# Eleven constant tables asked for by ScalarE's queue instead of the sync queue

## What was changed

The loop that asks for the eleven tables is taken out of the sync engine's program and put into ScalarE's, just ahead of ScalarE's wait for them. The sync engine's first transfer is then X. Nothing else is altered.

```diff
@@ block.sync
-        for dst, src in ((CT, "cT"), (MODB, "mod_b"), (NGAIN, "gains"), (ID, "ident"), (CQ, "mask"),
-                         (RGP, "rg_par"), (H0, "rg_h0"), (KVB, "kv_b"), (EA, "pick_head"), (BM, "req_rows"), (MQ, "pick_q")):
-            sp.dma_start(dst[:], I[src]).then_inc(S["consts"], 16)
...
@@ block.scalar
+        for dst, src in ((CT, "cT"), (MODB, "mod_b"), (NGAIN, "gains"), (ID, "ident"), (CQ, "mask"),
+                         (RGP, "rg_par"), (H0, "rg_h0"), (KVB, "kv_b"), (EA, "pick_head"), (BM, "req_rows"), (MQ, "pick_q")):
+            act.dma_start(dst[:], I[src]).then_inc(S["consts"], 16)
         act.wait_ge(S["consts"], 16 * N_CONSTS)
         act.wait_ge(S["filled"], 3)
         act.activation(SG[:], CT[:], ACT.Sigmoid).then_inc(S["sigmoid"], 1)
```

## The program it belongs to

```
mod = silu(c) @ mod_w[l] + mod_b[l]            # shift, scale, gate
sh1, sc1, g1, sh2, sc2, g2 = split(mod, 6)
hn  = x * rsqrt(mean(x*x) + EPS) * gain * (1 + sc1) + sh1
out = rglru_block(hn)   (layer 0)   |   forgetting_attention(hn)   (layer 1)
x   = x + (1 + g1) * out
x   = x + (1 + g2) * conv_ffn(modnorm(x, sh2, sc2))
```

## The kernel as it stood

| what | value |
|---|---|
| time, median of 3 runs | 3156.83 us (3156.17 to 3159.67) |
| the profiled execution's span | 3155.4 us |
| TensorE busy over the span | 3008.5 us (95%) |
| VectorE, GpSimd, ScalarE busy | 1391.4, 1134.5, 871.4 us |
| constants, issue to landing | 1.6 to 2.0 us each, 24 to 64 KB for eight of them |
| X, issue to landing | 13.4 us, 4360 KB |
| modulation slices of the opening, issue to landing | 13.2 us median, 512 KB each, 16 of them |
| TensorE begins the sums over channels | 30.65 us |
| TensorE begins the first projection | 49.45 us |

### Its profile

One profiled execution on the slowest core, in us unless ns is written; L12 is line 12 of the kernel. 1 busy time (PEld: TensorE's weight loads), 2 busy tenths in 40 slices (PEclk: granted clock), 3 DMA queues, 4 the chain that ended last, 5 costly groups with the idle time before them and its releaser, 6 DMA issues.

```text
span 3155.4 us, 48936 instructions
## 1 busy us (share of the span) xinstructions
PE 3008.5 (95%) x19238; PEld 2815.9 (89%) x19238; DVE 1391.4 (44%) x2014; ACT 871.4 (28%) x1464; POOL 1134.5 (36%) x567
## 2 busy tenths in 40 slices
PE   6999999899999999998999899989899999999996
PEld 4878789899999999998999767648899999999996
DVE  6454672543434444445103266542543444344345
ACT  3233440341212212123212155541341312122122
POOL 1322236333333333333333255533333333333331
PEclk8999999999999999999999899999999999999998
DMA  6666222111111111111534464683111111111111
GB/s 224 248 217 237 76 93 67 53 40 47 40 46 43 43 47 40 47 41 40 180 127 179 134 139 104 175 332 125 42 45 47 40 47 40 47 40 47 41 45 69
DMA packets 100217, 294.60 MB, mean 93 GB/s; under 512 B 15008, under 2 KB 16416, under 8 KB 99856
## 3 DMA queue, kind: packets, MB, share of 16 engines
q1 hardware_dynamic: 86368, 243.53, 23.4%
q10 hardware_dynamic: 13744, 49.61, 4.5%
HBM read 253.00 MB, written 40.10 MB: 93 GB/s over the span
## 4 chain that ended last, share of the span: by engine, by line
PE 41%; issue 31%; POOL 10%; DMA 1%; DVE 1%; ACT 1%; SPq 0%; POOLq 0%; DVEq 0%; ACTq 0%
PE PS L666 33%; POOL WH L602 6%; POOL WL L605 4%; PE PS L975 2%; PE PS L958 2%; PE PS L942 1%; PE PS L943 1%; DMA WRAW<-in_wstream 1%; ACT PX L1403 1%; DMA KB<-in_cache_k 0%; PE PS L989 0%; DVE X L2033 0%; PE PS L1021 0%; DMA Q<-logs 0%; PE PS L944 0%
## 5 line engine op out<-in xcount | busy, mean ns | idle before, releaser
L602 POOL TENSOR_TENSOR WH<-WRAW,ZERO 128x1024 fp32r<-128x1024 f32 x212 | 415.5, 1960 | 1780.3 <-ACTq L1108 1262.5
L666 PE MATMUL PS<-HH,WH 128*128 128x342 f32 (+1 forms) x3120 | 693.0, 330 | 8.6 <-ACT YG L1196 3.1
L666 PE MATMUL PS<-HL,WH 128*128 128x342 f32 (+1 forms) x3120 | 692.5, 330 | 0.0
L666 PE MATMUL PS<-HH,WL 128*128 128x342 f32 (+1 forms) x3120 | 690.7, 330 | 0.0
L666 PEld LDWEIGHTS PS<-HH,WH 128*128 128x128 f32 x3120 | 551.9, 189 | 17.3 <-issue 13.9
L605 POOL TENSOR_TENSOR WL<-WRAW,WH 128x1024 fp32r<-128x1024 f32 x212 | 551.8, 2603 | 16.6
L666 PEld LDWEIGHTS PS<-HH,WL 128*128 128x128 f32 x3120 | 554.5, 189 | 1.6
L666 PEld LDWEIGHTS PS<-HL,WH 128*128 128x128 f32 x3120 | 555.2, 189 | 0.2
L1801 DVE SCALAR_TENSOR_TENSOR FC<-FU,FCW,FC 128x1026 f32<-128x1026 f32 x96 | 238.1, 2480 | 574.4 <-ACT FC L1255 574.4
L666 PE MATMUL PS<-AH,WH 128*128 128x342 f32 (+1 forms) x1152 | 257.4, 332 | 6.8 <-DVE AL L1819 4.9
L666 PE MATMUL PS<-AH,WL 128*128 128x342 f32 (+1 forms) x1152 | 255.8, 330 | 0.0
(11 more groups left out here) (263 smaller groups left out, 3576.6 us busy)
## 6 DMA issues: line engine op xcount, KB each, us to landing
WRAW<-in_wstream SPq DMA_DIRECT2D x212, 512.0 KB, 3.4
MS<-in_mod_w SPq DMA_DIRECT2D x96, 512.0 KB, 7.0
KB<-in_cache_k SPq DMA_DIRECT2D x32, 512.0 KB, 9.0
VB<-in_cache_v SPq DMA_DIRECT2D x32, 512.0 KB, 7.8
K<-k_split SPq DMA_DIRECT2D x48, 256.0 KB
Q<-q_split SPq DMA_DIRECT2D x48, 256.0 KB
out_kv<-STG ACTq DMA_DIRECT2D x16, 545.0 KB, 3.2
MU<-in_mod_w SPq DMA_DIRECT2D x16, 512.0 KB, 13.2
```

What stands on the lines that cost most here:

```text
L602: pool.tensor_tensor(WH[:, u, :], WRAW[:, u, :], ZERO[:].broadcast_to([P, UNIT]), ALU.add).then_inc(hi.sem, 1)
L666: mm = pe.matmul(PS[:, o:o + hi - lo], lhs(n), rhs[:, k, lo:hi], start=first and n == 0 and m == 0, stop=last and n == len(kts) - 1 and m ...
```

## Timing with the edit

The kernel needs nearly the same time, 0.19% more.

| | before | after |
|---|---|---|
| time, median of 18 runs each | 3156.5 us (3154.24 to 3162.07) | 3162.35 us (3159.76 to 3166.51) |
| the profiled execution's span | 3155.4 us | 3158.5 us |
| last constant landed (first use by ScalarE) | 7.10 us | 18.96 us |
| VectorE begins the additions of squares | 20.84 us | 27.59 us |
| the six additions take | 7.94 us | 15.14 us |

The ratio is 1.0019, 95% interval 1.0012 to 1.0026: slower by 0.19%, which is 6.0 us (3.8 to 8.2) of 3156.5; the medians differ by 5.9 us. Single executions of either kernel spread over some 7 us, so one profiled span is a weak measure of so small a difference. The opening of the two traces is a sharp one.

What follows compares the result with a forecast made beforehand. TensorE was taken to bound the span, transfers the first 50 us. A stream gain of 3 to 5 us, half or more eaten by late constants, left about 1.8 us net: 3155.0 us, range 3151.5 to 3159.5 us.

Steps and rivals of the forecast that it cites:

- The stream gains 3 to 5 us from the early X: Opening transfers: X asked for 5.2 us earlier, less at most 2.2 us of engine time for constants, gains 3 to 5 us.
- The last constant lands at 10 to 15 us: ScalarE's queue beside X: last constant lands at 10 to 15 us, eating half or more of the gain.
- gate-weight loads said to take 2.9 and 5.8 us beside a burst of slices: Two loads cited from the profile as showing that sharing delays small loads: 2.9 and 5.8 us to landing.
- The slower case that the prediction named: Constants' short rows alternate with X's, landing at 17 us; sums 3.5 us late, 3160 us; slower by over 0.2%: chance 0.07.
- The additions take 7.94 us wherever they stand: VectorE before TensorE's sums: never stated; the slower case put additions near 26 us and sums near 34 us.
- ScalarE's squares at 16 to 17 us: First squares after the change come at 16 to 17 us, so constants landing by 8 us cost nothing.
- nothing after the first projection is altered: Rest of the kernel: nothing after the stream is altered, so a gain at the first projection should stay to the end.

## Review

### Why the prediction was wrong

The main cause of the measured outcome: the constants, now transferred beside X, land at 18.96 us in place of 7.1 us, and through VectorE, which makes small tables from them before it adds up the squares, this makes TensorE's sums over channels begin at 42.78 us in place of 30.65 us. After a partial return, the first projection begins 5.03 us late, and the kernel takes 3162.35 us in place of 3156.5 us. Of the 12.13 us at the sums, 7.20 us are VectorE's additions of squares, which, coming late, met GpSimd's weight splits and took 15.14 us in place of 7.94 us. With the first split held until the additions were done, the first projection began at 50.65 us, only 1.20 us later than in the kernel before, and the time was 3159.21 us.

The forecast was 3155.0 us (3151.5 to 3159.5), a gain of 1.8 us on the 3156.83 us then known: X would come some 5 us earlier, and constants landing at 10 to 15 us would eat half of that or more. Point by point:

- **The stream gains 3 to 5 us from the early X: held.** X landed at 15.05 us (0.75 + 14.3) where it had landed at 19.3 us (5.92 + 13.4), 4.3 us earlier, and the first weight split began at 27.90 us in place of 31.61 us, 3.7 us earlier.
- **The last constant lands at 10 to 15 us: this step failed.** It landed at 18.96 us. The estimate was carried over, without a working, from gate-weight loads said to take 2.9 and 5.8 us beside a burst of slices. That row was misread: 2.9, 3.1 and 5.8 us are the shortest, the median and the longest of ten loads, and the two beside the burst took 3.3 and 5.8 us. They are no small loads either: 384 KB each in rows of 3 KB, where the largest table has 64 KB and the eleven make 1,472 short packets. From 7 to 15 us the two queues moved 743 and 744 packets, one for one; X has 1,024 rows, so 1,472 packets that alternate with the sync queue's are still landing after all of X has, as measured (X at 15.05 us). The slower case that the prediction named, short rows alternating with X's long ones and landing at 17 us, had this right and was given a small chance. With X and the slices behind it held back until the constants were there, the same queue landed them in 1.6 to 2.1 us each.
- **The additions take 7.94 us wherever they stand: this step failed as well, unsaid.** The slow case was worked out with additions near 26 us, sums near 34 us and a time of 3160 us. The additions did begin near there, at 27.59 us, but took 15.14 us: the same early stream that was counted as the gain also delivered the weights earlier, and GpSimd's splits, from 27.90 us on, fell on the additions. With the first split held until the additions were done, they took 7.94 us again and the sums began at 35.70 us.

The two steps can be priced at the first projection. With the splits held, the late constants alone turn the forecast gain into 1.20 us lost; the additions' meeting with the splits adds 3.83 us, to 5.03 us. The prediction's own steps would have warned: constants at 15 us, then 8.3 us of tables and 7.94 us of additions, put the sums at 31.2 us, already later than the 30.65 us of before. It also had ScalarE's squares at 16 to 17 us; ScalarE waits for the same constants, and they came at 20.76 us, which VectorE's tables hid.

The sum, as it was: the constants are 11.86 us later; VectorE's earlier idle time of 5.34 us absorbs part, and the additions begin 6.75 us later. They take 7.20 us longer. TensorE had come to the sums (to the loading of their weights) 1.87 us after the last addition and now comes 0.05 us after it, which takes off 1.82 us: 6.75 + 7.20 - 1.82 = 12.13 us at the sums. From the sums to the first projection the way is 11.70 us in place of 18.80 us, 7.10 us shorter, for two reasons that need each other. The remaining slices of modulation weights have landed already, where TensorE had waited until 40.62 us for the last one ahead of the spread (its products that hand the reciprocal root to all partitions). And three operations of the root no longer meet the splits: they take 0.44 us each where they had taken 1.47, 2.02 and 2.48 us. Alone that would have returned little, since the last of them was done at 40.79 us, some 0.8 us before the spread. In the run with the first split held, where the slices had landed but two of these operations still took 2.02 and 2.46 us, the way was 14.95 us: of the 7.10 us, 3.85 us come without the quick root and 3.25 us with it. 12.13 - 7.10 = 5.03 us.

That nothing after the first projection is altered held well: the first gate product of the recurrence is 5.1 us later, at 127.7 us. TensorE's granted clock did sink while it waited for the additions, to 0.57 of full speed between 27.6 and 42.8 us, a mix of its levels of 2.4 and 1.2 GHz. From the spread to the first projection, though, it was 0.93 where it had been 0.50, and the shift is the same 5 us at the first projection (54.48 us) and long after the clock's return (127.7 us), so the clock is not where the time went.

Two runs tell lateness from its effect. With the kernel before left as it was, but its constants used only once X had landed, the additions took 15.14 us, the first projection began at 57.46 us and the time was 3163.97 us. With the change in place, but VectorE's small tables made after the first norm, the constants were as late (19.01 us), the additions began at 22.02 us, the first projection at 45.29 us and the time was 3154.96 us (ratio to before 0.9996, interval 0.9987 to 1.0004). So the time was lost in VectorE's order of work, behind the constants, and not in the transfers of X or of the weights: once the tables stood elsewhere, the earlier stream brought the first projection 4.16 us ahead of the kernel before, though the time can't be told from that kernel's 3156.98 us.

### What to carry to other kernels

A transfer moved to another queue is not moved out of the way: it shares the same transfer engines, and a few small tables beside one large load can land after it, here at 18.96 us against 15.05 us. Count rows, not bytes: 1,472 short rows beside X's 1,024 long ones. Before small loads that several engines wait for are put beside a large one, follow what hangs on the last of them: here VectorE had 8 us of work to do behind it and only some 5 us of idle time to give. And when a stream comes earlier, look at what it starts earlier, because that work can fall on an operation that used to run undisturbed.

### What the runs showed of the hardware

**Two queues with work moved equal numbers of packets, not of bytes.** From 7 to 15 us the changed kernel's sync queue moved 743 packets and ScalarE's queue 744, while the bytes were 2.92 and 0.26 MB; a 4 KB table took 12.5 us to land beside X and the slices and 1.7 us without them. That the engines alternate between the queues is argued from these counts, not shown packet by packet. The Trainium skill, "DMA: Bandwidth & Descriptors", section on queues, rings and completion order, says that each engine goes round between the queues it has work for, packet by packet; the counts agree, if the page and the profile mean the same by a packet.

**VectorE's additions and GpSimd's splits nearly take turns.** The additions took 1.30 us alone and 2.87 or 3.32 us beside the splits, longer by 1.57 or 2.02 us; the splits took 1.89 and 2.35 us alone and 2.74 to 2.94 and 3.28 us beside the additions. Six additions (7.8 us) and four split operations (8.5 us) alone make 16.3 us, and the stretch that held them all lasted 15.1 us. The Trainium skill, "SBUF — State Buffer", section on SBUF's two separate sides, says that a VectorE operation with two inputs in SBUF and a GpSimd operation that reads SBUF hold one shared port in turn, each for its whole length; the measured stretch agrees but for some 1.1 us of overlap.
